# Eight more pieces of the input projection as seven products of quarters, with weight blocks in three places

## The edit

The four column groups `ao`, `av`, `cq` and `ck` (eight pieces) are computed by the same seven products as the gate pieces. For them, all four sums of weights are formed on VectorE one slot ahead; the three shared products go to the bank `value_ps`, which no unit uses yet; VectorE forms all sums of products, and where a piece needs a sigmoid, a square or a multiply by the gain, it is taken from the recombined result in SBUF instead of from PSUM. The sums of `h` are formed in slot 2 instead of slot 9. The weight blocks rotate over three places from the start, and the places of two expert chunks are loaded after the second branch block's pieces instead of the first's. `vals` and `out_gate` are laid out by halves of 256 columns.

```diff
-        vals = early[:, 24 * SEQ:24 * SEQ + 3 * TT * WIDTH].rearrange("p (n t c) -> p n t c", n=3, t=TT)
+        vals = early[:, 24 * SEQ:24 * SEQ + 3 * TT * WIDTH].rearrange("p (n h t c) -> p n h t c", n=3, h=2, t=TT)
...
-        quarters = [mem[:, 4096:4096 + 3 * 512].rearrange("p (j k n) -> p j k n", j=3, n=P) for mem in (early, expert0)]
+        quarters = [mem[:, at:at + 3 * 512].rearrange("p (j k n) -> p j k n", j=3, n=P)
+                    for mem, at in ((expert0, 4096), (gates, 3072), (early, 4096), (expert0, 4096))]
+        unscaled = [mid[:, 2048 + 512 * n:2560 + 512 * n] for n in range(2)]
         h_sums = mid[:, 6144:8192].rearrange("p (j k n) -> p j k n", j=4, n=P)
-        out_gate = stream[:, 8192:8192 + TT * WIDTH].rearrange("p (t c) -> p t c", t=TT)
+        out_gate = stream[:, 8192:8192 + TT * WIDTH].rearrange("p (h t c) -> p h t c", h=2, t=TT)
...
-        home = [n % 2 for n in range(first_gates)] + [2, 0, 1, 2, 0, 1] + [2, 1, 0, 1]
+        home = [n % 3 for n in range(n_in + 4)]
...
+        early_quartered = [piece_of(name, half) for name in ("ao", "av", "cq", "ck") for half in range(2)]
+        quartered = early_quartered + gate_pieces
+
+        def quarters_of(i):
+
+            return quarters[quartered.index(i) % 2 + (2 if i in gate_pieces else 0)]
...
+        def shared_of(i):
+
+            at = 512 * (quartered.index(i) % 2)
+            return work[:, at:at + 512] if i in gate_pieces else gates[:, 4608 + at:5120 + at]
+
+        def both_of(i):
+
+            n = quartered.index(i) % 2
+            return rs_w[n][:, 0:P] if i in gate_pieces else gates[:, 5632 + P * n:5760 + P * n]
+
+        def result_of(i):
+
+            kind, name, n = PIECES[i]
+            if kind == "gate":
+                return gate_of(n)
+            if kind == "norm":
+                return unscaled[norm_pieces.index(i) % 2]
+            return (out_gate[:, n] if name == "ao" else vals[:, VAL[name], n]).rearrange("p t c -> p (t c)")
+
+        def value_of(name, t, at, width):
+
+            return vals[:, VAL[name], at // 256, t, at % 256:at % 256 + width]
...
-                        sp.wait_ge(piece_done, last_piece[n_in] + 1)
+                        sp.wait_ge(piece_done, last_piece[n_in + 1] + 1)
...
+                    if i - 1 in quartered and i - 1 in norm_pieces:
+                        j = norm_pieces.index(i - 1)
+                        if j >= 2:
+                            act.wait_ge(ss_done, j - 1)
+                        act.wait_ge(z_ready, quartered.index(i - 1) + 1)
+                        act.activation(sq[j % 2], unscaled[j % 2], ACT.Square).then_inc(sq_ready, 1)
+                    if i - 1 in quartered and PIECES[i - 1][1] == "ao":
+                        act.wait_ge(z_ready, quartered.index(i - 1) + 1)
+                        act.activation(result_of(i - 1), result_of(i - 1), ACT.Sigmoid).then_inc(bank_free[(i - 1) % 2], 1)
+                    if i in quartered:
+                        q = quartered.index(i)
+                        act.wait_ge(shared_done, q + 1)
+                        if q >= 2:
+                            act.wait_ge(z_ready, q - 1)
+                        act.copy(shared_of(i)[:, 0:3 * P], (sum_ps if i in gate_pieces else value_ps)[:, 0:3 * P]).then_inc(shared_read, 1)
+                        if i == IG - 1:
+                            act.wait_ge(ig_parts, 1)
+                            act.copy(part_gates, piece_ps[IG % 2][:, 0:SEQ]).then_inc(ig_parts_read, 1)
...
+                    q = quartered.index(i)
+                    s1, s2, s4 = (quarters_of(i)[:, j] for j in range(3))
+                    if i in gate_pieces:
+                        g = gate_pieces.index(i)
+                        dve.wait_ge(w_sums_p, 2 * g + 1)
+                        dve.tensor_tensor(s2, s1, quarter(i, 0, 0), ALU.subtract).then_inc(w_sums_v, 1)
+                        dve.wait_ge(w_sums_v, 2 * g + 1)
+                        dve.tensor_tensor(s4, quarter(i, 0, 1), s2, ALU.subtract).then_inc(w_sums_v, 1)
+                        return
+                    b = piece_block[i]
+                    dve.wait_ge(block_in[home[b]], 16 * turn_of(b))
+                    if q >= 2:
+                        dve.wait_ge(piece_done, quartered[q - 2] + 1)
+                    dve.tensor_tensor(s1, quarter(i, 1, 0), quarter(i, 1, 1), ALU.add).then_inc(w_sums_d, 1)
+                    dve.wait_ge(w_sums_d, 4 * q + 1)
+                    dve.tensor_tensor(quarter(i, 1, 0), quarter(i, 0, 0), quarter(i, 1, 0), ALU.subtract).then_inc(w_sums_d, 1)
+                    dve.tensor_tensor(s2, s1, quarter(i, 0, 0), ALU.subtract).then_inc(w_sums_d, 1)
+                    dve.wait_ge(w_sums_d, 4 * q + 3)
+                    dve.tensor_tensor(s4, quarter(i, 0, 1), s2, ALU.subtract).then_inc(w_sums_d, 1)
+
+                z_steps = 0
 
                 def sum_products(i):
 
-                    n, ps, got = PIECES[i][2], piece_ps[i % 2], shared_of(PIECES[i][2])
-                    both = rs_w[n % 2][:, 0:P]
-                    z = gate_of(n)
+                    nonlocal z_steps
+                    kind, q, ps, got, both, z = PIECES[i][0], quartered.index(i), piece_ps[i % 2], shared_of(i), both_of(i), result_of(i)
                     dve.wait_ge(piece_done, i + 1)
-                    dve.wait_ge(shared_read, n + 1)
+                    dve.wait_ge(shared_read, q + 1)
                     dve.tensor_tensor(both, ps[:, 3 * P:4 * P], got[:, 0:P], ALU.add).then_inc(z_step, 1)
-                    dve.tensor_tensor(z[:, 0:3 * P], ps[:, 0:3 * P], got, ALU.add).then_inc(bank_free[i % 2], 1)
-                    dve.wait_ge(shared_sum, n + 1)
-                    dve.wait_ge(z_step, 2 * n + 1)
-                    dve.tensor_tensor(z[:, 3 * P:4 * P], shared_pair(n), both, ALU.add).then_inc(z_step, 1)
-                    dve.wait_ge(bank_free[i % 2], freed(i))
-                    dve.tensor_tensor(z[:, P:3 * P].rearrange("p (j n) -> p j n", j=2), z[:, P:3 * P].rearrange("p (j n) -> p j n", j=2),
-                                      both.unsqueeze(1).to_broadcast([P, 2, P]), ALU.add).then_inc(z_ready, 1)
+                    z_steps += 1
+                    if kind == "norm" and q == quartered.index(norm_pieces[0]):
+                        dve.wait_ge(z_ready, q)
+                    if kind == "norm" and norm_pieces.index(i) >= 2:
+                        dve.wait_ge(sq_ready, norm_pieces.index(i) - 1)
+                    first = dve.tensor_tensor(z[:, 0:3 * P], ps[:, 0:3 * P], got[:, 0:3 * P], ALU.add)
+                    if kind == "gate" or PIECES[i][1] == "av":
+                        first.then_inc(bank_free[i % 2], 1)
+                    else:
+                        first.then_inc(z_step, 1)
+                        z_steps += 1
+                    if kind == "gate":
+                        dve.wait_ge(shared_sum, PIECES[i][2] + 1)
+                    else:
+                        dve.tensor_tensor(got[:, 3 * P:4 * P], got[:, P:2 * P], got[:, 2 * P:3 * P], ALU.add).then_inc(z_step, 1)
+                        z_steps += 1
+                    dve.wait_ge(z_step, z_steps)
+                    dve.tensor_tensor(z[:, 3 * P:4 * P], got[:, 3 * P:4 * P], both, ALU.add).then_inc(z_step, 1)
+                    z_steps += 1
+                    if kind == "gate" or PIECES[i][1] == "av":
+                        dve.wait_ge(bank_free[i % 2], freed(i))
+                    middle = z[:, P:3 * P].rearrange("p (j n) -> p j n", j=2)
+                    dve.tensor_tensor(middle, middle, both.unsqueeze(1).to_broadcast([P, 2, P]), ALU.add).then_inc(z_ready, 1)
+                    if kind == "norm":
+                        j, name = norm_pieces.index(i), PIECES[i][1]
+                        dve.wait_ge(z_step, z_steps)
+                        dve.wait_ge(z_ready, q + 1)
+                        if j >= 2:
+                            dve.wait_ge(qk_ready, j - 1)
+                        else:
+                            dve.wait_ge(conv_ready, len(conv_pieces))
+                        dve.tensor_scalar(ug[j % 2], z, par[:, gain[name]:gain[name] + 1], None, ALU.mult).then_inc(bank_free[i % 2], 1)
...
-                    if i - 1 in gate_pieces:
+                    if i - 1 in quartered:
                         sum_products(i - 1)
-                    if i + 1 in gate_pieces:
+                    if i + 1 in quartered:
                         weight_sums(i + 1)
-                    if i == IG + 3:
+                    if i == 2:
...
+                        if i in quartered:
+                            q = quartered.index(i)
+                            s1, s2, s4 = (quarters_of(i)[:, j] for j in range(3))
+
+                            def product(out, w_part, h_part):
+                                for k in range(4):
+                                    if kind == "value":
```

(98 more changed lines are left out.)

25 lines of the change are left out of this document (7 added, 18 removed).

## The computation

```python
D_MODEL, SEQ = 1024, 256                       # one sequence, one layer, float32
h = rmsnorm(x, norm_g)                         # 256 x 1024
aq, ak, av, ao, ai, af, bq, bk, bv, cq, ck, cv, gates = split(h @ w_in)   # 1024 x 8200
# A (4 heads of 128): causal convolution + silu on aq, ak; mLSTM with av, gates ai, af; normed, * sigmoid(ao)
# B (8 heads of 64): rmsnorm(bq), rmsnorm(bk) per head; banded attention over bv
# C (4 heads, 2 x 64): rmsnorm(cq), rmsnorm(ck) per head of 64; differential attention over cv, normed
g = sigmoid(gates)                             # 256 x 3 x 1024
y = g[0] * (ha @ w_br[0]) + g[1] * (hb @ w_br[1]) + g[2] * (hc @ w_br[2])
x = x + y @ w_o
x = x + hier_moe(rmsnorm(x))                   # top-1 of 4 groups, top-2 of its 8 experts, 32 experts of width 256
```

## The kernel as it stood

| | |
|---|---|
| time, median of 3 (lowest to highest) | 568.56 us (568.16 to 569.81) |
| the profiled execution | 568.35 us, span 566.6 us |
| TensorE busy | 554.5 us, 98% of the span, granted clock 0.997 |
| VectorE, ScalarE, GpSimd busy | 186.3, 123.7, 78.1 us |
| input projection with its attention units | to 263.8 us of the span |
| branch products, output product | 263.8 to 277.6 to 305.2 to about 338 us |
| chain that ended last | TensorE 91%, DMA 6% |

### One profiled run, no edit

How to read it: one execution, slowest core, us unless ns; L and a number is a source line. 1 busy time by engine, 2 the same in 40 slices (tenths; PEclk the granted TensorE clock), 3 DMA queues, 4 the chain that set the end, 5 groups by cost and what they waited for, 6 DMA issues and landing times.

```text
span 566.6 us, 9234 instructions
## 1 busy us (share of the span) xinstructions
PE 554.5 (98%) x3672; PEld 371.2 (66%) x3672; DVE 186.3 (33%) x594; ACT 123.7 (22%) x317; POOL 78.1 (14%) x78
## 2 busy tenths in 40 slices
PE   8999999999999999999999999999999999999995
PEld 4873488668857999999886567555555444444441
DVE  3440212234435566763111145331111121222112
ACT  3101212344654222422000125011111111111101
POOL 0012600100023444450032000000000000000000
PEclk9999999999999999999999999999999999999998
DMA  9954334440743333422999908899999999999982
GB/s 268 301 188 162 137 145 149 149 149 18 280 149 120 119 120 121 149 120 95 407 416 381 403 8 300 315 419 421 420 419 422 419 421 420 419 420 420 420 357 78
DMA packets 41466, 150.77 MB, mean 266 GB/s; under 512 B 6300, under 2 KB 8908, under 8 KB 29004
## 3 DMA queue, kind: packets, MB, share of 16 engines
q1 hardware_dynamic: 40640, 149.51, 67.9%
q10 hardware_dynamic: 780, 0.62, 0.4%
HBM read 149.07 MB, written 1.05 MB: 265 GB/s over the span
## 4 chain that ended last, share of the span: by engine, by line
PE 91%; DMA 6%; DVE 1%; ACT 1%; SPq 0%; issue 0%; DVEq 0%
PE piece L1724 15%; PE piece L1686 10%; PE piece L1692 8%; PE sum_ps L566 8%; PE score L566 7%; PE piece L1747 7%; PE sum_ps L1692 6%; PE piece L1805 5%; DMA gates<-in_w_e_up_dram 5%; PE score L619 4%; PE piece L637 4%; PE outT_ps L619 4%; PE score L1571 2%; PE sum_ps L520 1%; PE sum_ps L1652 1%; PE turn_ps L1588 1%
## 5 line engine op out<-in xcount | busy, mean ns | idle before, releaser
L1724 PE MATMUL piece<-mid,stream 128*128 128x256 f32 x384 | 85.7, 380 | 0.7 <-DVE mid L1073 0.5
L1724 PEld LDWEIGHTS piece<-mid,stream 128*128 128x128 f32 x384 | 72.2, 190 | 13.2 <-issue 3.6
L1686 PE MATMUL piece<-stream,mid 128*128 128x512 f32 x128 | 56.9, 594 | 0.7 <-ACT stream L982 0.7
L1686 PEld LDWEIGHTS piece<-stream,mid 128*128 128x128 f32 x128 | 23.8, 190 | 28.8 <-issue 27.2
L1747 PE MATMUL piece<-mid,stream 128*128 128x256 f32 x128 | 27.8, 379 | 0.0
L1747 PEld LDWEIGHTS piece<-mid,stream 128*128 128x128 f32 x128 | 24.3, 190 | 3.3
L637 PE MATMUL piece<-work 64*128 64x512 f32 x52 | 25.8, 615 | 0.3 <-ACT work L628 0.3
L555 DVE COPY work<-stream 128x256 f32 x56 | 12.7, 289 | 31.5 <-issue 31.4
L596 DVE COPY work<-score 128x256 f32<-128x256 f32 x8 | 3.4, 425 | 59.7 <-PE score L589 59.7
L793 POOL TENSOR_TENSOR early<-work,mid 128x512 f32<-128x512 f32 x8 | 10.2, 1275 | 92.1 <-ACT mid L958 92.1
L628 ACT COPY work<-score 128x512 f32<-128x512 f32 x16 | 9.4, 587 | 61.9 <-PE score L619 54.5
(11 more groups left out here) (361 smaller groups left out, 1079.4 us busy)
## 6 DMA issues: line engine op xcount, KB each, us to landing
stream<-in_w_in_dram SPq DMA_DIRECT2D x13, 2048.0 KB, 7.8
early<-in_w_e_gate_dram SPq DMA_DIRECT2D x11, 1024.0 KB, 20.1
early<-in_w_e_down_dram SPq DMA_DIRECT2D x11, 1024.0 KB, 27.3
mid<-in_w_e_gate_dram SPq DMA_DIRECT2D x9, 1024.0 KB, 14.5
stream<-in_w_e_down_dram SPq DMA_DIRECT2D x8, 1024.0 KB, 22.5
expert<-in_w_e_up_dram SPq DMA_DIRECT2D x7, 1024.0 KB, 20.5
early<-in_w_e_up_dram SPq DMA_DIRECT2D x7, 1024.0 KB, 26.4
gates<-in_w_e_up_dram SPq DMA_DIRECT2D x7, 1024.0 KB, 15.9
```

The costliest lines, as they stand in the source:

```text
L1686: ins = pe.matmul(ps[:, :], hT[:, k, P * n:P * n + P], w[:, k, :], start=(k == 0), stop=(k == KD - 1))
L1724: ins = pe.matmul(ps[:, SEQ * half:SEQ * half + SEQ], w[:, k, P * ch:P * ch + P], hT[:, k, :], start=(k == 0), stop=(k == KD - 1))
```

## Measured

The kernel now needs 0.66% more time.

| | before | after |
|---|---|---|
| time, median | 568.94 us of 4 runs (568.16 to 569.81) | 572.26 us of 4 runs (571.86 to 572.48) |
| ratio after / before | | 1.0066, 95% interval 1.0054 to 1.0079 |
| profiled span | 566.6 us | 570.5 us |
| TensorE busy | 554.5 us | 552.5 us |
| VectorE busy | 186.3 us | 227.8 us |

The kernel became slower by 0.66%, some 3.8 us (the two medians alone are 3.3 us apart, the two profiled spans 3.9 us). TensorE has less to do and the span is longer: it waits.

A forecast was written before the change was run, and what follows sets the result against it. TensorE, busy 98% of the time, was taken to bound the span. 5.8 us saved less 1.6 us lost gives 4.2 us, rounded for small seams: 568.56 - 4.0 = 564.6 us, range 562.6 to 567.4 us.

The forecast's parts named there:

- The step that failed: Projection: VectorE's added recombination, weight sums and gain multiply, some 5 us per 6.25 us slot, hide except at one place.
- The eight pieces' saving: Projection, TensorE: value, query and key pieces take 6.25 us in quarters instead of 6.97 us; eight save 5.8 us.
- The wait ahead of branch A's first values: Output gate's shared bank comes free only after recombination and sigmoid: TensorE waits 2.3 us instead of 0.69, 1.6 us lost.
- The output block behind two expert chunks: Late in the projection, one output block of weights queued behind two expert chunks, landing in 12.5 us before, just fits.
- The rival: VectorE falls behind beside input gates' chain and scores; TensorE waits about 1 us at each of eight pieces: 570.5 us; slower: 0.08.

## Looking back

### Why the prediction was wrong

**The measured outcome and its cause.** Forecast were 564.6 us and a gain of 4.0 us; the kernel took 572.26 us, a ratio of 1.0066 (1.0054 to 1.0079). The main cause is that VectorE, which got all sums of weights and of products of the eight pieces, works from 57 to 70.5 us beside GpSimd's twelve additions of the attention biases, and both read two operands from SBUF. Its sums of weights take 1.22 to 1.35 us there instead of 0.68 us, and the input gates' last step behind them comes 5.6 us late: it starts at 72.80 us, and without GpSimd's additions at 67.75 us, in an execution in which all this began 0.55 us later. TensorE waits 4.32 us for it and then runs at the lower clock. With GpSimd's additions left out and VectorE adding the mask alone in their place, the kernel took 567.02 us, a ratio of 0.9967 instead of 1.0066: 5.6 us. Four other edits, which left the additions in, moved the ratio by between -0.0023 and +0.0018, 1.3 us less to 1.0 us more, which is no more than the width of their intervals.

**The mechanism.** The Trainium skill, in "SBUF — State Buffer", section "Who interferes with whom", states that a VectorE instruction with two SBUF inputs contends with a GpSimd instruction that reads SBUF, and that whoever comes first blocks the other for its whole instruction. The traces agree on who is held up: after the change, the sums with two SBUF operands took 1.22 to 1.35 us for 0.68 us beside GpSimd, while the recombination's step with one operand in PSUM took 0.54 us in the same stretch against 0.55 us alone. On the size they show less: a whole addition took 0.82 us in the kernel before, and the sums grew by 0.53 to 0.67 us each. The runs show that the additions are the cause; that it hangs on where the operands lie is read from these durations, as no run moved an operand.

**The step that failed** is that VectorE's new work, some 5 us in a slot of 6.25 us, hides except at one place. The 0.68 us for a sum of weights behind it was read at 206.74 us, in a gap between two of GpSimd's own instructions (206.08 to 208.75 us). The slots of the new pieces overlap GpSimd's 9.8 us of additions. Seven sums of weights beside them cost 0.53 to 0.67 us more each, 4.1 us in all, and short steps 2.2 us more; VectorE had 0.6 us of idle time to set against it, which leaves about 5.6 us. Without the additions the step held: VectorE kept pace. The page before showed VectorE 33% and GpSimd 14% busy; neither share says where the two meet. The forecast had asked which engine waits for which, and not which engine would run beside the moved work, though the trace of the kernel before had a small VectorE step at 0.82 us beside these additions that takes 0.16 us without them.

**The margin.** Left alone, VectorE ended the input gates' last step 1.2 us before TensorE came for it. A delay of 5.6 us had to show as a wait of over 4 us. With these steps issued ahead of the weight sums, the wait left its place and 2.02 us came back at the next, for VectorE's copy of the sums: 571.23 us (570.59 to 572.33), a ratio of 1.0063 for 1.0066.

**The clock, not in the forecast at all.** Behind the wait of 4.32 us TensorE was granted 0.52 of its clock, 1.2 GHz instead of 2.4 GHz, from 73 to 79 us. Three small products and the three products of quarters behind them then took 1.70 and 4.71 us, where they take 0.99 and 2.78 us at the full clock: 2.6 us, which is 0.6 of the wait itself on top of it.

**The eight pieces' saving was right in kind and too large.** Forecast were 8 x 0.72 = 5.8 us. From the starts in the trace without GpSimd's additions, and with the waits ahead of branch A's values taken out, two pieces of the output gate save 1.2 us, two of branch A's values 1.2 us, the first three query and key pieces 1.96 us and the last 0.2 us: 4.6 us, 0.57 us a piece. For the query and key pieces these are the starts of scores in the kernel before, where the first of these pieces starts at 70.25 us; without the additions the three starts are 70.09, 90.67 and 99.33 us:

```profile
92.79 0.82 PE L1571 MATMUL score<-early 128*128 128x128 f32 x4
...
101.65 0.82 PE L1571 MATMUL score<-early 128*128 128x128 f32 x4
```

6.25 us for a piece held in the middle of a run of them (62.85 to 69.10 us); what it replaces took 6.90 to 6.97 us. With their first and last products the new pieces took 6.3 to 6.5 us, and a wait of 0.19 us for ScalarE's squares fell on the last.

**The wait ahead of branch A's first values was right**: 2.3 us forecast, 2.37 us measured, for 0.69 us before, and for the reason given. Giving the bank back after the recombination alone did not help (572.41 us, ratio 1.0075), since TensorE then came earlier to a step that VectorE had not reached: 4.95 us of waiting instead of 4.32 us. Where VectorE was not late at that step, it counted: 0.9930 instead of 0.9967 without GpSimd's additions, and 1.0043 instead of 1.0084 with them four slots later.

**The sum by what was measured**, against the kernel before: -4.6 us of products, +1.7 us ahead of branch A's values, +4.3 us at the input gates, +2.6 us of clock: +4.0 us. The trace has a little more: the first score of slot 13 starts at 105.91 us instead of 101.65 us, +4.3 us, and the output product at 309.47 instead of 305.22 us: all of it arose before 106 us.

**The output block behind two expert chunks** did fit, as forecast: it landed in 11.9 us, and TensorE went into the output product without a wait. **The rival** that was given for the other side, 570.5 us by a microsecond at each of eight pieces, named the right engine and the wrong form: one long wait, its chance put at 0.08. Its sum was off too: eight waits of 1 us on top of 564.6 us make 572.6 us, which would have met the measured time by luck, as there were no eight short waits.

**A first cure fell.** With GpSimd's additions moved four slots later the kernel took 573.66 us (571.03 to 577.25). In the profiled execution it had won 4.1 us by 93 us, and lost 4.68 us in a wait and more at the lower clock in slot 12, where TensorE again hangs on VectorE. Later slots, in which VectorE has less to do, were not tried. The spread of that run stays open: the profiled execution, the slowest, was 4.9 us longer than that of the change, 2.9 us of it by the last product (567.14 us for 564.26 us) and the other 2 us behind it, where the results are stored. Why the clock falls behind a 2.4 us wait in some executions and not in others stays open too.

### What to carry to other kernels

Before work is moved onto VectorE, look at what GpSimd does in the same microseconds, and take the duration from a stretch in which the two overlap as they will. A budget of 5 in 6.25 us has no room for an engine that is held up; the first thing that broke here was a short chain queued behind the bulk work, and issuing it earlier handed part of the wait on. A wait of TensorE costs more than its length where the clock falls behind it.

### What the runs showed of the hardware

Sums of two SBUF operands, 128 x 512 in float32, went from 0.68 us to 1.22 to 1.35 us on VectorE beside GpSimd's additions of 128 x 256, and those from 6.57 us for eight to 9.33 us. Some small steps suffer more in proportion: with the additions four slots later, a step on two columns took 0.89 us instead of 0.17 us beside them, and a multiply of 128 x 512 by a column 0.90 us instead of 0.49 us. Not all are hit: in the change as it stands, a 128 x 128 sum of two SBUF operands at 66.38 us took its usual 0.28 us. Gaps of TensorE of 4.3 to 5.0 us were followed by some 3 to 6 us at the lower clock in all four traces that have one. A gap of 2.37 us was followed by the full clock in two profiled executions (the change as it stands, and without the additions), by 0.51 from 55 to 62 us in a third (the additions later) and by 0.57 from 57 to 61 us in a fourth (the input gates' steps first).
